# A hybrid attention and convolution block: the first tile loaded in five parts, the last output block finished in two halves

### Which function is being tuned?

```python
# D_MODEL 1024, BATCH 8, SEQ 2048, DEPTH 1; 4 heads; both branches 512 wide
def reference(x, w_in, lambda_qk, subln_w, w_attn_proj, conv_w, conv_b, conv_ln_g, conv_ln_b,
              w_conv_proj, b_conv_proj, w_out, post_ln_g, post_ln_b, rel_bias):
    h = x
    for l in range(DEPTH):
        proj = h @ w_in[l]                                   # (B,S,D_IN)
        q, k, v, g_attn, glu, g_conv, gates = jnp.split(proj, SPLITS, axis=-1)
        o = diff_attention(q, k, v, lam, rel_bias)            # causal, T5 bias, (B,S,H,2d)
        o = rms_norm(o, subln_w[l]) * (1.0 - lambda_init)
        o = o.reshape(B, S, ATTN_WIDTH) * jax.nn.silu(g_attn)
        y_attn = o @ w_attn_proj[l]
        a, bgate = jnp.split(glu, 2, axis=-1)
        u = a * jax.nn.sigmoid(bgate)
        u = causal_depthwise_conv(u, conv_w[l], conv_b[l])    # 31 taps
        u = layer_norm(u, conv_ln_g[l], conv_ln_b[l])
        u = jax.nn.silu(u) * jax.nn.silu(g_conv)
        y_conv = u @ w_conv_proj[l] + b_conv_proj[l]
        gate_attn, gate_conv = jnp.split(gates, 2, axis=-1)
        merged = jax.nn.sigmoid(gate_attn) * y_attn + jax.nn.sigmoid(gate_conv) * y_conv
        out = merged @ w_out[l]
        h = layer_norm(DEEPNORM_ALPHA * h + out, post_ln_g[l], post_ln_b[l])
    return h
```

### Which lines change?

Tile 0, `wv` and the head-0 weights are each loaded in five parts: three of two channel blocks as before, and two of one block (`PARTS`). The `init` items of tile 0 follow these parts; tile 1 keeps its four. For block 15 the output projection is issued as two halves of 512 columns, each with its own signal, in place of one item that alternates between the halves. Residual, row sum and squares of block 15 are done per half (`residh`, `sqrh`), and the two sums are joined in `neg`, `st1` and `st2`. On VectorE, `st1` and `st2` of block 14 move ahead of its second `cent`; on ScalarE, the squares of block 15's first half stand ahead of block 14's first `scaled`.

```diff
+PARTS = ((0, 2), (2, 4), (4, 6), (6, 7), (7, 8))
...
# ORDER. pe: seven more "i" for tile 0; the end of the list:
-        "...mmoommmmoo"
+        "...mmoommmmohh"
# act, the end:   Q sqr, P sqrh, Z scaled
-        "...GGGGGGGGQZQZ"
+        "...GGGGGGGGQPZPZ"
# dve, the end:   R resid, n neg, z cent, i st1, j st2, e residh, E ends
-        "...RnzzijRnzijzEE"
+        "...RnzijzeenzijzEE"
# pool: three more "x" (loads) at the start
...
-    loads = [x for k in range(4) for x in (("x0", k), ("wv", k), ("wh0", k))] + [("x1", k) for k in range(4)]
+    loads = [x for k in range(len(PARTS)) for x in (("x0", k), ("wv", k), ("wh0", k))] + [("x1", k) for k in range(4)]
...
             wait_x(t, k)
-            q.wait_ge("wv%d" % k if b > 3 else "whp%d" % k, 16)
+            for i in (k,) if t == 0 else (3, 4) if k == 3 else (k,):
+                q.wait_ge("wv%d" % i if b > 3 else "whp%d" % i, 16)
...
-            for c in (2 * k, 2 * k + 1):
+            for c in range(*PARTS[k]) if t == 0 else (2 * k, 2 * k + 1):
                 ins = e.matmul(ps[b][:, :], left(c), right(c), start=(c == 0), stop=(c == KC - 1))
...
+        def out_half(k, hf):
+            ti, r = k // 4, k % 4
+            bank = plan.bank["outh", k, hf]
+            wait_emptied(("outh", k, hf))
+            for c in range(KC):
+                q.wait_ge("mt", no["mt", ti, 256 * (r // 2), c])
+                q.wait_ge("wo%d" % c, 16)
+                ins = e.matmul(ps[bank][:, :], mergedT[ti % 2][:, c, r * 128:(r + 1) * 128], wout[:, c, hf * 512:(hf + 1) * 512],
+                               start=(c == 0), stop=(c == KC - 1))
+            ins.then_inc(signals["outh"], 1)
...
+            elif kind == "sqrh":
+                k, i = a
+                half = slice(512 * i, 512 * i + 512)
+                q.wait_ge("residh", i + 1)
+                q.wait_ge("sqr", no["sqr", k - 2])
+                e.activation(out=junk[k % 2][:, half], in_=hres[k % NSL][:, half], func=AF.Square, scale=D ** -0.5,
+                             accum_out=bst[k % NSL][:, 2 + i:3 + i]).then_inc(signals["sqrh"], 1)
...
+            elif kind == "residh":
+                k, i = a
+                sl = k % NSL
+                half = slice(512 * i, 512 * i + 512)
+                q.wait_ge("outh", i + 1)
+                q.wait_ge("xres%d" % (k % NXR), 16 * (k // NXR + 1))
+                q.wait_ge("y%d" % sl, 16 * (k // NSL))
+                e.scalar_tensor_tensor(out=hres[sl][:, half], in0=xres[k % NXR][:, half], scalar=ALPHA, in1=ps[plan.bank["outh", k, i]][:, :],
+                                       op0=ALU.mult, op1=ALU.add, accum_out=bst[sl][:, i:i + 1]).then_inc(signals["residh"], 1)
...
             if what == "x1":
+                e.dma_start(out=xT[:, 2 * n:2 * n + 2, cols(1)], in_=xt0_d[1][n]).then_inc(signals["x1%d" % n], 16)
+            elif what in ("x0", "wv", "wh0"):
+                c, c1 = PARTS[n]
+                i, own = c // 2, slice(c % 2, c % 2 + c1 - c)
+                if what == "x0":
+                    e.dma_start(out=xT[:, c:c1, cols(0)], in_=xt0_d[0][i][:, own, :]).then_inc(signals["x0%d" % n], 16)
+                elif what == "wv":
+                    e.dma_start(out=wv[:, c:c1, :], in_=wv_d[i][:, own, :]).then_inc(signals["wv%d" % n], 16)
+                else:
+                    e.dma_start(out=wh[0][:, c:c1, :], in_=wh0_d[i][:, own, :]).then_inc(signals["whp%d" % n], 16)
```

More of the change, by code:

```diff
@@ L82 @@
     "pe": (
[L83 to L87, removed]
+        "iiiiiiiiiiiiiiiiiiiiiiiiiiiivvvvqkgiiiiiiiiiiiiiiiiiiiiivvvvqkgbabaqkvvvvbaRqkvvvvbababababababababababababasCsspgssppqsspCpsspkpsspkpsspCps"
+        "spkpsspspCpsspgsspppsspppssptspskpsspMpsspqpssppqsptspspsVpsspqpssppCsptsppsgsppsspqsspCpsspkpssptpspgssppsCpsskpsspkpsspCpspgpsspptspskpssM"
+        "psspqpssppgpspsptspsVpsspqpsspqppssCpsstppgsspppqsspCsspkpsstppgssppsCpsskpsspkpsspCpspgpsspptspskpssMpsspqpssppgpspsptspsVpsspqpsspqppssCps"
+        "stppgspspcsspppssCpsscpsspstppsgpsspCsppcpsspcspsppCsspgpsspptspscpssppMspcspspgsspptspcVpccpcccctcctcmmmmmmmmmmoommoommmmmmoommoommmmmmmoom"
+        "mmoommmmmoommmmmohh"    ),
     "act": (
@@ L91 @@
         "ceeeeSgeeeeceooMoeeceegeeeLRcyoooyccyccycccccGGGGGGGGGGGGGGGGGGGGQQNNGGGGQQNNGGGGGGGGGGGGQQNNGGGGQQNNGGGGGGGGGGGGGGQQNGGNGGGGQQNGGNGGGGGGGGQ"
-        "QNGGNGGGGGGGGQZQZ"),
+        "QNGGNGGGGGGGGQPZPZ"    ),
     "dve": (
@@ L96 @@
         "AcTsmcUfFcTAUccccwWwWwWwWwWwWwWwWwWwWRijRhijhGDwWGDwWRijRhijhGDwWGDwWwWwWwWwWRijRhijhGDwWGDwWRijRhijhGDwWGDwWwWwWwWwWwWRijRhijhwWwWwWRijRhij"
-        "hwWwWwWwWwWRijRhijhHwWwWHwWwWwWRnzzijRnzijzEE"),
+        "hwWwWwWwWwWRijRhijhHwWwWHwWwWwWRnzijzeenzijzEE"    ),
     "pool": (
-        "xxxxxxxxxxxxxxxxxxxx1xxxxYYYYoxQpoQpoQpSSSoYSQpYYoQpYoQpxoQpoSQSSYpSYYoQpYoQpoQpoSSSQSYpcYcoYQpcocQxYxpcocQpSSScoxcQcSpcccxxxxxxxxxxxmxxxxcc"
-        "mccmmmmmmmmrrmmrrmmmmmmrrmmrrmmmmmmmrrGmDmmGDrrGmDmmGmDmrrmDmDmmmrZrZ"),
+        "xxxxxxxxxxxxxxxxxxxxxxx1xxxxYYYYoxQpoQpoQpSSSoYSQpYYoQpYoQpxoQpoSQSSYpSYYoQpYoQpoQpoSSSQSYpcYcoYQpcocQxYxpcocQpSSScoxcQcSpcccxxxxxxxxxxxmxxx"
+        "xccmccmmmmmmmmrrmmrrmmmmmmrrmmrrmmmmmmmrrGmDmmGDrrGmDmmGmDmrrmDmDmmmrZrZ"    ),
     "sp": (
-        "12uuuuuuuuuuuuuuuunxxxxxssxxssxxssxxssxxssxxssxssssss"),
+        "12uuuuuuuuuuuuuuuunxxxxxssxxssxxssxxssxxssxxssxssssss"    ),
 }
@@ L135, in pieces @@
     a, b = NTB - 2, NTB - 1
-    pe = {"i": [("init", t, k, bank) for t in range(2) for k in range(3) for bank in (4, 5, 6, 7, 1, 2, 3)],
+    pe = {"i": [("init", t, k, bank) for t in range(2) for k in range(4 - t) for bank in (4, 5, 6, 7, 1, 2, 3)],
           "q": unit("q", q), "k": unit("k", k), "g": unit("ga", ga), "v": unit("v", range(NTB)), "b": unit("b", mt), "a": unit("a", mt),
@@ L139, in pieces @@
           "s": each("scores", range(len(STEPS))), "p": each("pv", range(len(STEPS))), "t": each("tr", TILES), "m": each("mg", merge_units()),
-          "o": each("out", range(NTB))}
+          "o": each("out", range(NTB - 1)), "h": [("outh", b, 0), ("outh", b, 1)]}
     act = {"v": each("v_act", V_ACT), "k": each("k", k), "g": each("t_ga", each("ga", ga)), "b": each("t_b", each("b", mt)),
@@ L144, in pieces @@
            "L": each("lnv", range(4)), "R": each("rstd", range(4)), "G": each("sig", [(*u, p) for u in merge_units() for p in range(2)]),
-           "Q": each("sqr", range(NTB)), "N": each("nrm", blocks), "Z": [("scaled", a, 0), ("scaled", a, 1)]}
+           "Q": each("sqr", range(NTB - 1)), "P": [("sqrh", b, 0), ("sqrh", b, 1)], "N": each("nrm", blocks), "Z": [("scaled", a, 0), ("scaled", a, 1)]}
     dve = {"0": [("setup",)], "1": [("eyes2",)], "2": [("lhsg",)], "3": [("gfar",)], "4": [("grow",)], "5": [("bt8",)], "6": [("lamq",)],
@@ L150, in pieces @@
            "d": each("od", TILES), "s": each("ssq", TILES), "m": each("ms", TILES), "f": each("f1", TILES), "F": each("f2", TILES),
-           "T": each("oaT", TILES), "w": each("m1", merge_units()), "W": each("m2", merge_units()), "R": each("resid", range(NTB)),
+           "T": each("oaT", TILES), "w": each("m1", merge_units()), "W": each("m2", merge_units()), "R": each("resid", range(NTB - 1)), "e": [("residh", b, 0), ("residh", b, 1)],
            "i": each("st1", range(NTB)), "j": each("st2", range(NTB)), "h": each("sh", blocks), "G": each("gain_dve", range(8)),
@@ L195, in emptier @@
         return {"conv": lambda: [("y", *a)], "mean": lambda: [("mean_sb", *a)], "var": lambda: [("var_sb", *a)], "rows": lambda: [("grow",)],
-                "scores": lambda: [("exp", *a)] * 2, "tr": lambda: [("oaT", *a)], "out": lambda: [("resid", *a)] * 2}[kind]()
+                "scores": lambda: [("exp", *a)] * 2, "tr": lambda: [("oaT", *a)], "out": lambda: [("resid", *a)] * 2,
+                "outh": lambda: [("residh", *a)]}[kind]()
     def banks(self):
@@ L223, in banks @@
                 pair = turn["out", a[0] // 2] % 2 * 4
-                banks = [pair + a[0] % 2 * 2, pair + a[0] % 2 * 2 + 1]
+                banks = [pair + a[0] % 2 * 2, pair + a[0] % 2 * 2 + 1] if kind == "out" else [pair + a[0] % 2 * 2 + a[1]]
             self.bank[item] = banks[0] if len(banks) == 1 else tuple(banks)
@@ L461, in build @@
     junk = [A.alloc("junk", [128, D], BF16) for _ in range(2)]
-    bst = [A.alloc("bst", [128, 4], F32) for _ in range(NSL)]
+    bst = [A.alloc("bst", [128, 8], F32) for _ in range(NSL)]
     nmr = [A.alloc("nmr", [128, 2], F32) for _ in range(NSL)]
@@ L469, in build @@
     kinds = sorted({item[0] for e in ENGINES for item in order[e]})
-    loads = (["x0%d" % k for k in range(4)] + ["x1%d" % k for k in range(4)] + ["x2", "x3"] + ["wv%d" % k for k in range(4)] +
-             ["whp%d" % k for k in range(4)] + ["wh_0", "wh_1", "wab_0", "wab_1", "wgc_in", "wcp_in", "wap_in"] +
+    loads = (["x0%d" % k for k in range(5)] + ["x1%d" % k for k in range(4)] + ["x2", "x3"] + ["wv%d" % k for k in range(5)] +
```

(40 more changed lines are left out.)

### Where does the old version spend its time?

How to read it: one execution, slowest core, us unless ns; L and a number is a source line. 1 busy time by engine, 2 the same in 40 slices (tenths; PEclk the granted TensorE clock), 3 DMA queues, 4 the chain that set the end, 5 groups by cost and what they waited for, 6 DMA issues and landing times.

```text
span 648.1 us, 12391 instructions; the slowest of 8 cores (644.7 to 648.1 us)
## 1 busy us (share of the span) xinstructions
PE 593.0 (92%) x4223; PEld 310.2 (48%) x4282; DVE 298.9 (46%) x524; ACT 305.3 (47%) x462; POOL 214.7 (33%) x214
## 2 busy tenths in 40 slices
PE   3896999999999999899988986899999999999993
PEld 1342444454555555455544542344444444467771
DVE  1123321213666356635563676722266336634366
ACT  0221111367788778777886655322244233324442
POOL 8000000003162325222443437762222222227852
PEclk9998999999999999999999998899999999999997
DMA  8994272012301112121011434299123023112322
GB/s 110 169 154 73 62 135 36 12 51 53 77 16 40 49 37 55 43 52 43 1 40 31 73 61 97 43 165 212 36 97 131 32 66 122 74 29 82 145 90 83
DMA packets 28322, 48.27 MB, mean 74 GB/s; under 512 B 6079, under 2 KB 19812, under 8 KB 27876
## 3 DMA queue, kind: packets, MB, share of 16 engines
q0 software_dynamic: 9152, 19.93, 19.9%
q1 hardware_dynamic: 19108, 27.54, 13.8%
HBM read 50.13 MB, written 8.39 MB: 90 GB/s over the span
## 4 chain that ended last, share of the span: by engine, by line
PE 70%; DMA 8%; DVE 6%; issue 5%; POOL 4%; ACT 3%; SPq 2%; DVEq 0%; ACTq 0%; POOLq 0%
PE pd L509 43%; PE pd L673 8%; PE pd L622 8%; PE pd L564 5%; PE pd L602 5%; DMA xT<-xt 4%; DMA bcp<-b_conv_proj 2%; PE pd L592 2%; SPq L1233 1%; DMA wg<-w_gate 1%; DMA u<-upad 1%; POOL xT L1089 1%; DVE od L988 1%; ACT pT L742 1%; DVE th L825 1%
## 5 line engine op out<-in xcount | busy, mean ns | idle before, releaser
L742 ACT ACTIVATE pT<-pd 128x1024 bf16<-128x1024 f32 (+3 forms) x160 | 138.0, 901 | 37.7 <-PE pd L602 33.5
L509 PE MATMUL pd<-xT,wg 128*128 128x512 bf16 (+1 forms) x629 | 116.6, 336 | 1.5 <-DMA wg<-w_gate 0.9
L622 PE MATMUL pd<-vaug,pT 128*128 128x130 bf16 x1088 | 85.6, 221 | 2.6 <-ACT osb L751 1.7
L509 PEld LDWEIGHTS pd<-xT,wg 128*128 128x128 bf16 x640 | 62.5, 98 | 50.2 <-issue 1.4
L622 PEld LDWEIGHTS pd<-vaug,pT 128*128 128x128 bf16 x1088 | 65.2, 98 | 40.8 <-issue 31.3
L509 PE MATMUL pd<-xT,wh 128*128 128x512 bf16 x311 | 73.9, 379 | 8.3 <-DVE sga L825 3.2
L791 ACT ACTIVATE sg<-pd 128x512 f32<-128x512 f32 (+1 forms) x80 | 39.0, 508 | 87.2 <-PE pd L509 76.5
L1181 POOL TENSOR_TENSOR mergedT<-sg,sg 128x512 bf16<-128x512 f32 (+1 forms) x40 | 45.8, 1148 | 87.1 <-DVE sg L1013 87.1
L715 ACT ACTIVATE th<-pd 128x512 f32<-128x512 f32 x48 | 28.4, 599 | 75.9 <-PE pd L509 56.0
L509 PE MATMUL pd<-xT,wab 128*128 128x512 bf16 x251 | 58.1, 392 | 5.1 <-DVE vaug L891 4.7
L673 PE MATMUL pd<-wout,mergedT 128*128 128x512 bf16 x249 | 55.7, 379 | 0.5 <-POOL mergedT L1181 0.2
(11 more groups left out here) (121 smaller groups left out, 739.0 us busy)
## 6 DMA issues: line engine op xcount, KB each, us to landing
xres<-x SPq DMA_DIRECT2D x16, 512.0 KB, 3.5
y<-hres SPq DMA_DIRECT2D x14, 512.0 KB, 2.6
u<-upad SPq DMA_DIRECT2D x192, 33.8 KB, 1.9
wg<-w_gate POOLq DMA_DIRECT2D x8, 512.0 KB, 14.3
wh<-w_head POOLq DMA_DIRECT2D x3, 768.0 KB, 9.0
u<-upad SPq DMA_DIRECT2D x64, 33.7 KB, 1.9
xT<-xt POOLq DMA_DIRECT2D x8, 256.0 KB, 16.1
wab<-w_ab POOLq DMA_DIRECT2D x4, 512.0 KB, 16.7
```

Source lines behind the costliest of these rows:

```text
L509: ins = e.matmul(out, left(c), right(c), start=(c == 0), stop=(c == n - 1))
L622: ins = e.matmul(ps[own][:, col:col + 130], pT[i % 4][:, c, (rr - r) * 128:(rr - r + 1) * 128], vaug[:, j, h, :], start=(j == 0 and first) ...
L742: e.activation(out=pT[i % 4][:, :, 0:ncol], in_=src[:, :, 0:ncol], func=AF.Exp, scale=SCALE).then_inc(signals["exp"], 1)
```

### How fast was the old version?

| what | value |
|---|---|
| median of 3 runs | 650.56 us (649.62 to 651.17) |
| the profiled execution: time, span of its slowest core | 649.61 us, 648.1 us |
| spans of the 8 cores | 644.7 to 648.1 us |
| mean granted TensorE clock of a core | 0.981 to 0.990 |
| busy share PE, DVE, ACT, POOL | 92%, 46%, 47%, 33% |
| chain that ended last, by engine | PE 70%, DMA 8%, DVE 6%, issue 5%, POOL 4%, ACT 3% |
| in that chain | DMA xT<-xt 4%, DMA bcp<-b_conv_proj 2% |

### What happened to the run time?

The kernel needs nearly the same time, 0.16% more.

With the change the kernel takes 651.65 us in the median, against 650.48 us of the kernel before in runs beside it. The ratio is 1.0016 (95% interval 1.0009 to 1.0023): 1.0 us slower.

The account below looks back on a forecast made before the run. Loads were taken to bound TensorE at the start, the wait behind b_conv_proj to hold it before 61 us, and VectorE to work almost without pause at the end. Sum: 0 + 0.2 + 0.1, so 650.8 us, between 649.5 and 652.2.

Parts of the forecast that it names:

- TensorE leaves tile 0 some 1 us earlier: Start, first tile: with the last part halved, half its products can run before the last load lands, saving some 1 us.
- What is won there is lost before 61 us: Before 61 us: TensorE waits until VectorE, held by b_conv_proj, empties a bank; idle 5.7 us in place of 4.7.
- The stream of loads a little later: 0.2 us: Load stream: smaller transfers and three more issues may make it a little later, 0.2 us on the sum.
- The end 0 to 0.3 us later: Block 15, VectorE: residual halves take 1.4 us against 1.22, two last operations stay; end 0 to 0.3 us later.

### Why the time rose by 1 us where 0.3 us was expected

**The main cause.** The split loads at the start (single channel blocks in place of pairs) make the stream of large loads end later, 58.2 us in place of 57.2 on the mean of the cores, and with it the small loads that stand behind tile 2. VectorE goes on behind b_conv_proj at 59.5 us in place of 58.4, and in every core of both kernels TensorE resumes 1.7 us after that, out of its idle time near 60 us: at 61.2 us in place of 60.1. From there on both kernels need the same on the mean of the cores (572.8 us to the residual of block 14, then 10.8 us to the end), so the 1.1 us arrives whole: 651.65 against 650.48 us. With the five parts alone the ratio to the kernel before was 1.0014 (1.0005 to 1.0023), with the two halves alone 1.0000 (0.9990 to 1.0009). The small loads go by the end of the large stream more than by their release: in all eight kernels that release them at tile 2, VectorE goes on 1.2 to 1.4 us after the last packet of the large loads on the mean of the cores, while the time since tile 2 has landed differs (17.9 us before, 17.2 with the change). This fits the 1.9 us at tile 2 being only 1.1 us at VectorE. Why the two end together was not tested; released ten microseconds earlier, the small loads landed 9 to 10 us ahead of the stream's end.

**"TensorE leaves tile 0 some 1 us earlier": wrong, and in sign.** The reasoning was that the last load lands when it did, since the change takes no bytes off or on, and that fewer products stand behind it. The last products did shrink, to 1.8 us for seven. But the split loads landed later, and tile 0 ended 2.2 us later. The step that failed took the stream as going by its bytes alone. From 18 to 22 us the same stream ran at 144 GB/s instead of 167 on the mean of the cores, and a 1 KB packet took 128 ns there instead of 115. The cause is the run of one-block loads: with as many loads and small pieces spread over three parts tile 0 ended at 24.4 us, with six such loads in a row at 26.1, with twelve at 27.9 (24.0 before). Three more loads alone, or 1,024 halved pieces alone, gave 24.3 each. What makes the packets of such a run take longer is open.

The Trainium skill, "DMA: Bandwidth & Descriptors", section "Anatomy of one DMA — SWDGE (gpsimd) path", says that a load's fixed cost is mostly the confirmation of its last write, behind which the semaphore's increment waits. That would fit fewer packets in flight with shorter loads, but it does not explain packets that take longer, and no row here shows such a confirmation. Its "Rules for kernel authors" ask for at least 1 MiB in one DMA at full bandwidth and call transfers under 64 KB mostly overhead; the loads here went from 192 or 256 KB to half of that, well above the second bound, and a run of six of them alone, the last block as before, still took the rate of one core from 165 to 139 GB/s in that window, 16% less.

**"What is won there is lost before 61 us": right as a mechanism.** TensorE's idle time ahead of 61 us (4.68 us on the slowest core) takes up what happens to tile 0: a loss of 2.2 us here, and by the same wait it would have taken up the gain that was expected, though no run had such a gain. The forecast was that this idle time grows from 4.7 to 5.7 us; it shrank, from 4.2 to 3.4 us on the mean of the cores, since tile 0 was late and not early. Two comparisons show the mechanism. With the splits spread out, tile 0 was only 0.4 us late, and the kernel lost 0.17% all the same. With the small loads released ten microseconds earlier the idle time was gone, and then the 2.1 us between four and five parts at tile 0 were still 2.1 us at TensorE's products on wab near 57 us, and 2.0 us (1.4 to 2.6) in the mean span of the cores. It is this wait, and not the reasoning on tile 0, that kept the forecast of the time near what was measured: an error of 3 us at tile 0 did not reach the end.

**"The stream of loads a little later: 0.2 us": the mis-sized term.** It was the only term of the sum that counted, and it was 1.1 us. The forecast range held it only because it was wide; the sum was 0.3 us and the measured change 1.0. It had no measured basis: rows for it would have been the landing of the small loads, core by core. Which property of the loads it goes by is settled in part. Over all compared executions the mean span of the cores grew by 0.64 us (0.33 to 0.95) with the five parts alone, by 0.81 us (0.50 to 1.12) with the three splits spread over three parts, by 1.04 us (0.76 to 1.32) with six further loads in a run of twelve, by 0.34 us (0.01 to 0.67) with three more loads whose pieces keep their size, and by 0.08 us (-0.19 to 0.34) with 1,024 halved pieces in as many loads as before. So halved pieces alone do not cost the time, nor does GpSimd's later issue, which they share with the five parts. More loads do; whether smaller pieces add to them is not shown. The single traces scatter too much for this: TensorE resumed at 61.1 us with the halved pieces as with the five parts, and at 60.5 us with the loads unchanged in another run.

**"The end 0 to 0.3 us later": right, it was 0.0.** Two halves of the residual take 1.29 us from the first start to the second end where the whole takes 1.22. Block 15's first centring starts 5.06 us after block 14's residual in place of 5.11, runs at 0.75 us in place of 1.78, and the operation behind it then takes 1.22 us beside GpSimd's addition. Block 15's power starts 7.44 us after block 14's residual, before 7.43. The reason for the forecast held: block 14's second centring stands ahead of the first half, so the half can't start much earlier (3.33 us after block 14's residual, the whole one 3.50), and GpSimd's collision with VectorE moved but did not go.

### What carries over to other kernels?

Splitting the last load of a stage pays only if the split load lands when the whole one did; read the landing of the last piece after the change, since a run of short loads slows the stream even though the bytes are the same. Before cutting at one place, find the next wait of the engine and what ends it: an idle time of 4.7 us behind another chain swallows any gain ahead of it, and that other chain, here 0.3 MB of small loads issued late, is where time can be won (0.7%, or 6 us of the mean span, by releasing them from an earlier load) or lost (1.1 us). Where an effect of 1 us sits in a span that differs by 4 us from core to core, compare stretches between fixed points over all cores, and the mean span of the cores over all executions, not the two slowest cores: that mean told 0.1 from 0.6 us where the slowest core did not.

### What was not expected of the hardware?

- A run of six one-block loads (96 and 128 KB each) lowered the rate of the stream from 167 to 144 GB/s over 18 to 22 us, and one of twelve from 158 to 100 GB/s over 14 to 18 us, on the mean of the cores. The packets took longer there: a 1 KB packet 128 and 158 ns in place of 115. Over the whole stream that hardly shows (119 ns before, 118 with six in a row, 122 with twelve).
- It also drew the sixteen completions of a load apart, and they stayed apart: the last load of tile 1 completed between 28.1 and 30.6 us before and between 28.4 and 32.6 us after, so that nearly all of the lateness lies with the slowest engines (means over the cores). With the splits spread out it was 28.5 to 31.2 us.
- Small loads that are released ten microseconds earlier hold up the large stream beside them: tile 2 landed at 46.0 us in place of 40.4 on the mean of the cores.
- A VectorE operation on a single column took 1.22 us beside GpSimd's addition of 1.35 us, against 0.15 us for the operation of the kernel before in its place. The Trainium skill, "GPSIMD Engine Reference", section "Specifications", says that GpSimd shares its SBUF interfaces with VectorE, in contention with VectorE's instructions that have two SBUF inputs; this row, with inputs nmr and bst, agrees, as does the centring of 1.78 us against 0.74 undisturbed.
